# The order of the expert weight requests: the next turn's first-half weights ahead of this turn's second-half weights

### What is the reference?

```python
for l in range(2):
    mod = silu(c) @ w_ada[l] + b_ada[l]
    ...                                             # sh1, sc1, g1, sh2, sc2, g2 = split(mod, 6)
    h = rms_norm(x, attn_norm[l]) * (1 + sc1) + sh1
    x = x + g1 * mixer(h, ...)                      # both attentions, projections in and out
    h = rms_norm(x, ffn_norm[l]) * (1 + sc2) + sh2
    x = x + g2 * grouped_moe(h, router_w, router_b, w1[l], w3[l], w2[l])

def expert_block(xblk, e):                          # for the tokens routed to expert e
    return (silu(xblk @ w1[e]) * (xblk @ w3[e])) @ w2[e]    # 1024 -> 512 -> 1024
```

### Which lines change?

The first-half request for turn 4 is made right after that for turn 3, ahead of the second-half request for turn 3. From there on the first-half request for turn n+1 comes ahead of the second-half request for turn n, up to the last turn. The same transfers are made, under the same waits; the order of the requests differs.

```diff
-                next_up(0, rounds0 * 0 + 3)
+                next_up(0, rounds0 * 0 + 3), next_up(1, rounds0 * 0 + 4)
                 with sp.Fori(0, middle) as i:
                     for u in range(3):
                         next_down(u, i * 3 + (3 + u))
-                        next_up((u + 1) % 3, i * 3 + (4 + u))
-                for u in range(2):
-                    next_down(u, middle * 3 + (3 + u))
-                    next_up(u + 1, middle * 3 + (4 + u))
-                next_down(2, middle * 3 + 5)
+                        next_up((u + 2) % 3, i * 3 + (5 + u))
+                next_down(0, middle * 3 + 3)
+                next_up(2, middle * 3 + 5)
+                next_down(1, middle * 3 + 4), next_down(2, middle * 3 + 5)
```

### Where does the old version spend its time?

How to read it: one execution, slowest core, us unless ns; L and a number is a source line. 1 busy time by engine, 2 the same in 40 slices (tenths; PEclk the granted TensorE clock), 3 DMA queues, 4 the chain that set the end, 5 groups by cost and what they waited for, 6 DMA issues and landing times.

```text
span 1938.4 us, 29951 instructions
## 1 busy us (share of the span) xinstructions
PE 1608.2 (83%) x9962; PEld 969.7 (50%) x9962; DVE 932.4 (48%) x1825; ACT 323.6 (17%) x690; POOL 288.0 (15%) x402
## 2 busy tenths in 40 slices
PE   2899997947998878997749999887498799998873
PEld 1375545834554445554425654576354455554441
DVE  3866856253443333443377494833534334443324
ACT  2243326020000000000032333522000000000000
POOL 0013220001111111221100141300112111111110
PEclk9999998967999999999979999999599999999997
DMA  8951440643999999999488226244289999999994
GB/s 252 313 181 57 140 154 28 255 174 139 401 401 407 408 410 404 375 410 406 181 284 273 77 64 198 87 196 183 81 336 404 405 406 395 406 409 408 410 397 198
DMA packets 150930, 538.59 MB, mean 278 GB/s; under 512 B 16942, under 2 KB 109342, under 8 KB 117566
## 3 DMA queue, kind: packets, MB, share of 16 engines
q1 hardware_dynamic: 135440, 514.17, 69.0%
q0 software_dynamic: 11520, 16.82, 2.6%
q10 hardware_dynamic: 3888, 6.61, 1.0%
HBM read 533.34 MB, written 25.20 MB: 288 GB/s over the span
## 4 chain that ended last, share of the span: by engine, by line
PE 47%; DMA 31%; DVE 8%; issue 6%; SPq 5%; ACT 2%; DVEq 0%; POOL 0%; POOLq 0%; ACTq 0%
PE bank L577 43%; DMA ring<-w 17%; DMA pool_b<-w 7%; DMA pool_b<-b_ada 2%; PE bank L869 2%; DMA pool_a<-xn_rows,tok_now 2%; DMA y_rows<-pool_a,row_now 2%; DVE low L1267 2%; SPq L443 1%; PE bank L891 1%; SPq L427 1%; ACT pool_a L1149 1%; SPq L428 1%; DMA pool_a<-y_rows 1%; DVE ring L1446 1%
## 5 line engine op out<-in xcount | busy, mean ns | idle before, releaser
L577 PE MATMUL bank<-ring,pool_a 128*64 128x256 f32 (+2 forms) x3968 | 555.6, 443 | 110.7 <-DMA ring<-w 66.2
L577 PEld LDWEIGHTS bank<-ring,pool_a 128*64 128x64 f32 (+1 forms) x3968 | 295.0, 143 | 349.4 <-issue 187.0
L1706 DVE TENSOR_SCALAR pool_a<-pool_a 128x256 f32<-128x256 f32 x72 | 21.2, 294 | 590.8 <-ACT pool_a L1178 590.8
L577 PE MATMUL bank<-hT,ring 128*128 128x512 f32 (+1 forms) x672 | 297.6, 598 | 3.7 <-DVE hT L1319 3.4
L577 PEld LDWEIGHTS bank<-hT,ring 128*128 128x128 f32 (+1 forms) x672 | 124.4, 188 | 160.6 <-issue 156.2
L1178 ACT ACTIVATE pool_a<-bank 128x256 f32<-128x256 f32 x72 | 27.6, 383 | 1038.6 <-PE bank L577 1038.6
L577 PE MATMUL bank<-ring,hT 128*128 128x256 f32 x768 | 168.6, 380 | 1.9 <-ACT hT L1163 1.9
L577 PEld LDWEIGHTS bank<-ring,hT 128*128 128x128 f32 x768 | 145.0, 190 | 25.7 <-issue 6.4
L1707 DVE RECIPROCAL pool_a<-pool_a 128x256 f32<-128x256 f32 x72 | 126.2, 1753 | 2.5
L1719 DVE TENSOR_TENSOR pool_a<-bank,g_bc 64x512 f32<-64x512 f32 x144 | 99.2, 689 | 37.1 <-PE bank L577 32.8
L577 PE MATMUL bank<-hT,pool_a 128*64 128x256 f32 x768 | 91.2, 391 | 21.5 <-DMA hT<-w 21.5
(11 more groups left out here) (272 smaller groups left out, 1555.0 us busy)
## 6 DMA issues: line engine op xcount, KB each, us to landing
ring<-w SPq DMA_DIRECT2D x129, 2048.0 KB, 26.3
pool_b<-w SPq DMA_DIRECT2D x22, 2048.0 KB, 25.6
hT<-w SPq DMA_DIRECT2D x22, 2048.0 KB, 21.1
low<-w SPq DMA_DIRECT2D x22, 2048.0 KB, 23.0
ring<-w_ada SPq DMA_DIRECT2D x40, 1024.0 KB, 12.2
ring<-w_in SPq DMA_DIRECT2D x24, 1024.0 KB, 5.9
pool_b<-w_ada SPq DMA_DIRECT2D x16, 1024.0 KB
ring<-w_out SPq DMA_DIRECT2D x8, 1024.0 KB, 10.5
```

The source lines that it names most:

```text
L577: return nc.tensor.matmul(out, lhsT, rhs, start=start, stop=stop, skip_group_check=True)
L1706: own(V.tensor_scalar(e1, e1, 1.0, None, ALU.add), t, 2)
```

### How long did it take before?

| | |
|---|---|
| median of 3 runs | 1942.98 us (1938.66 to 1943.87) |
| profiled execution | 1940.22 us, its span 1938.4 us |
| TensorE (PE) busy | 1608.2 us, 83% of the span |
| VectorE (DVE) busy | 932.4 us, 48% |
| queue of the weight requests | 514.17 MB, 69.0% of the 16 DMA engines' span |
| weight transfers (w1, w3, w2) | 129 into `ring`, 22 each into `pool_b`, `hT` and `low`, 2048.0 KB each, 21 to 26 us from issue to landing |
| GB/s, 500 to 940 us and 1465 to 1905 us | 403 and 398 |

### What happened to the run time?

Run time went down by 1.2%.

The change takes the kernel from 1943.71 to 1924.27 us (medians of 6 runs each); the ratio is 0.9884, with an interval of 0.9858 to 0.9911. One of the six runs after the change fell in a slower state of the chip (2019.78 us, at a granted clock of 0.814) and is left out of the ratio. The profiled execution took 1924.03 us, its span 1922.3 us, 16.1 us less than before.

A forecast was written before the change was run, and what follows sets the result against it. The prediction took weight transfers, not TensorE, to bound the expert stage. From 1943 us it subtracted 10 for the holes at the start and 10 for the ends, giving 1923 us, range 1914 to 1934.

The forecast's parts named there:

- The hole at the start: Start of each layer's expert stage: queue empty about 8 us; the change fills 5.0 us, 10 us in all.
- The order of the last transfers: End of each layer: last first-half weights skip one 2048 KB second-half load; 5 us a layer, 10 us in all.
- both terms: In each layer, 5.0 us from the hole at the start and 5 us from the order of the last transfers.
- Nothing in between: Turns between start and end: each waits twice for less instead of once, at the same pitch; no gain.
- The two terms of 10 us: Over both layers: 10 us from the start's hole and 10 us from the order of the last transfers.
- The other side: Expert-stage turns: shorter, more frequent waits lower TensorE's clock, giving about 2030 us; chance of slower 0.04.

The follow-up runs named there:

- last two pairs: Against the kernel before, w1 and w3 of each layer's last two turns requested ahead of w2 of the turn before: 1936.91 us, ratio 0.9965.
- turns between: Against the kernel before, new order only from turn 5's first half to turn n-3's: 1942.74 us, ratio 0.9999.
- first pair: Against the kernel before, only w1 and w3 of turn 4 requested ahead of w2 of turn 3, in each layer: 1939.9 us, ratio 0.9972.
- all, second trace: The whole change run again beside its parts on the same chip, against the kernel before: 1922.42 us, ratio 0.9895.

### Why was the prediction right, and where it was right by luck?

**The main cause.** The weight transfers bound the expert stage, and in the old order SyncE's list left them without work: the first half of one turn stood behind the second half of the turn before, whose buffer comes free only after a later down product. At the start of layer 1 the request for turn 4's first half was made 7.8 us after its buffers were free; after the change it was 0.4 us. At the end, the last first half no longer stood behind a second half that is used later. The two expert stages became 10.9 and 9.8 us shorter in the traces, 20.6 us in all, and the kernel took 0.9884 of its time, about 20 us less (19.4 by the medians, 22.5 by the ratio), where 20 was forecast. The Trainium skill, in "DMA: Bandwidth & Descriptors", section "Anatomy of one DMA — SWDGE (gpsimd) path", says that a wait for a semaphore is held by the engine that issues a transfer and not by the DMA engines. The trace agrees for SyncE's requests: the 16 engines moved nothing from 1415 to 1420 us while free buffers stood waiting behind another request.

**The hole at the start: right.** The prediction took 5.0 us a layer from the distance between the end of an up product and the end of the next down product. In the first 30 us of the stage the DMA share rose from 0.68 to 0.84 in layer 0 and from 0.69 to 0.83 in layer 1, which is 4.8 and 4.2 us of transfer time. With this pair alone in the new order, layer 1's stage was 4.8 us shorter.

**The order of the last transfers: right in layer 1, too large in layer 0.** One second-half load of 2048 KB, 5.3 us, was to leave the way of the last first half. Counted from the end of turn 0's up product, layer 1's last up half came 10.8 us sooner (498.5 to 487.7), which is what both terms together gave. Of the 9.8 us by which the last down product came sooner, 4.2 are the hole, and 5.6 are left for the end. In layer 0, 10.9 less 4.8 less the 3.0 of the next point leaves 3.1 us. With the last two pairs alone in the new order the kernel gained 6.8 us (ratio 0.9965) where the sum had 10. The prediction took the two layers' ends for alike, but layer 0's last turn loads nothing: its up products start without a wait, and from the start of the last up half that waits for weights to that of the last down product it is 21.9 us (9.8 in layer 1). Whether that is why its end gave less is not shown.

**"Nothing in between": the step that failed.** The prediction read a mean DMA share of 0.99 over the 440 us of layer 1's stage as a queue that never runs dry, and took it for layer 0 as well. Layer 0 has a hole of 3.3 us, 330 us into its stage, behind a turn that loads nothing: there TensorE runs ahead, and a request that moves no bytes held up one that does for 8.2 us. The change closes it (share 0.89 to 0.99). Such a turn does not by itself empty the queue: layer 1 has three, and behind its first 30 us no stretch of 30 us under 0.99.

**The total: in part by luck.** By the traces the holes at the start gave 9.0 us, the ends 8.7 and this place 3.0. The two terms of 10 us were 2.3 us too large together, and a term that the sum put at nothing made up for it.

**The terms do not simply add, and the traces say where.** Made one at a time, the start, the end and the turns between gained 5.4, 6.8 and 0.2 us, 12.4 in all; together they gained 20.4 on the same chip. Without the first pair the change gained 8.9 us, without the turns between 12.0. The table gives, for the one profiled execution of each kernel, the length of each stage and the time in which the DMA engines stood idle in its first 450 us (fifteen stretches of 30 us, 30 us times what the share lacks to 1).

| In the new order | layer 0: stage, idle (us) | layer 1: stage, idle (us) |
|---|---|---|
| nothing (before) | 501.5, 13.2 | 508.3, 9.6 |
| first pair | 505.4, 15.6 | 503.5, 4.8 |
| last two pairs | 501.6, 16.5 | 504.7, 9.9 |
| turns between | 502.4, 10.2 | 508.1, 9.6 |
| all but the first pair | 498.3, 9.9 | 503.7, 9.9 |
| all but the turns between | 498.2, 11.7 | 499.2, 5.1 |
| all (the change) | 490.6, 5.1 | 498.5, 5.1 |
| all, second trace | 491.2, 4.8 | 498.0, 4.8 |

In layer 1 the terms add: first pair and last two pairs gave 4.8 and 3.5 us alone, 9.0 together, and the turns between add little. There the stage less its idle time is 498.5 to 498.7 us with the old end and 493.2 to 494.8 with the new one, so idle time and the end account for the whole gain. What is missing from the sum lies in layer 0. With the first pair alone the start's gain was lost there at the next turn without loads: a new hole of 4.2 us opened some 55 us into the stage, and it opened in the other kernel with the new start and the old middle too (3.9 us). The reading, which no run tests by itself, is that a queue that starts earlier is also empty earlier, and then the next wait in the list counts. The hole at 330 us, in the old order, was 3.3, 3.0, 6.3 and 6.6 us in four traces; the two long ones came with a longer wait for gathered token rows (2.1 to 2.2 us, for 0.8 to 0.9) and not with the first pair. The middle in the new order closes both holes. In microseconds of the whole kernel the division stays rough: the intervals of the ratios are 5 to 11 us wide, and each stage length comes from one execution. The whole change without its end was not run.

**The other side did not come.** More frequent stops were to lower TensorE's clock, to about 2030 us. With the turns between alone in the new order the kernel took 0.9999 of its time (0.9986 to 1.0013), and the mean granted clock of the whole change was 0.936 for 0.939. Up products that took at least 1.4 us longer than those at full clock (3.67 us for one half, 7.13 for both) became rarer in the two stages, 9 for 17. A single long stop can cost, though: with the turns between alone, 6.15 us of waiting at the end of layer 0 were followed by a granted clock of 0.50 and a product of 9.84 us for 7.13, which took back what the closed hole had given.

### What carries over to other kernels?

A list of requests with waits is a queue of its own: put the requests in the order in which their buffers come free, and count those that move no bytes, since they wait like the others. When transfers bound a stage, look for each place where the consumer runs ahead (the first turns, turns that load nothing), not at the mean busy share of the stage. Changing the order in one place only can move the dry spell to the next, as in layer 0 here, so its worth alone is no measure of its worth in the whole.

### What was not expected?

SyncE takes about 2.4 us from one request to the next even when nothing is left to wait for: w2 at 1420.43 and w1 at 1422.85 us, though that w1's buffers were free since 1415.03. This is part of the hole at the start, beside the wait itself.

The stretch between the two expert stages, in which the change moves no request, was the longest in the two traces of the change: from the last down product of layer 0 to the first token transposes of layer 1 it took 433.9 and 431.0 us there, 428.8 before, and 427.8 to 430.0 in the five partial kernels. Mainly for this reason the span of the first profiled run fell by 16.1 us and its two expert stages by 20.6. Whether that is chance or a cost of the change is open.
